# Four decay tables, a table of places and later bias rows in a diffusion trunk

### What does this kernel compute?

```python
def _retention_scores(q, k, log_g):          # six heads, both directions, chunks of 128
    dmat = jnp.where(diff >= 0, jnp.exp(log_g * diff), 0.0)
    return jnp.einsum('bhnid,bhnjd->bhnij', q, k) * dmat
def _layer(x, xc, mod, mod_c, ...):
    sh1, sc1, gt1, sh2, sc2, gt2 = jnp.split(mod, 6, axis=-1)   # mod = silu(c) @ w_ada + b_ada
    h = _rms(x, n1_g) * (1 + sc1) + sh1
    o_a, o_n, o_r = _gqa(...), _neigh_attn(...), _retention(...)
    x = x + gt1 * (concat(head_norm(o_a), head_norm(o_n), head_norm(o_r) * silu(g_r)) * mix_g @ w_out)
    h2 = _rms(x, n2_g) * (1 + sc2) + sh2
    return x + gt2 * _moe(h2)                # softmax router, 1 of 4 groups, top 2 of 16 experts
```

### Which lines change?

Retention keeps four sets of tables and two sets of backward exponentials, in memory that three score buffers and the gain `mix_g` held; nine score buffers are left, and the load of `mix_g` is issued behind the scores and the gates. TensorE transposes the last pair's output ahead of the next pair's scores. Room, tile and row of a place are worked out for the 16 places ahead of the router's result, and each use looks them up. Two bias rows of layer 0 (the one of layer 1) are added ahead of the wait for the ranks, three (one) after the order of the experts, two (none) behind the first transposed tile together with the overflow counts.

```diff
 ADA_ROUTE = [range(14, 17), range(22, 23)]
 ADA_SLOTS = [range(17, 21), range(23, 24)]
+ADA_FIRST_ROWS, ADA_LAST_ROWS = [range(16, 19), range(23, 24)], [range(19, 21), range(24, 24)]
...
-RET_BUFS = 12
+RET_BUFS = 9
...
-        near_tab = [tables_flat[:, 2 * LAGS * i:2 * LAGS * i + LAGS] for i in range(2)]
-        far_tab = [tables_flat[:, 2 * LAGS * i + LAGS:2 * LAGS * (i + 1)] for i in range(2)]
+        row_flat = R2[:].rearrange("p a b -> p (a b)")
+        backward = [(T[:, 6, 0:LAGS], T[:, 7, 0:LAGS]), (R3[:, 0, 0:LAGS], R3[:, 0, HALF:HALF + LAGS])]
+        table_sets = [(flat, 2 * LAGS * i) for flat in (tables_flat, row_flat) for i in range(2)]
+        near_tab = [flat[:, at:at + LAGS] for flat, at in table_sets]
+        far_tab = [flat[:, at + LAGS:at + 2 * LAGS] for flat, at in table_sets]
...
-            if i < 4:
-                return R2[:, i // 2, i % 2 * HALF:(i % 2 + 1) * HALF].rearrange("p (k c) -> p k c", k=2)
-            c0 = (A_K, N_K, N_V, R_K + P)[i // 2 - 2]
+            if i == RET_BUFS - 1:
+                return R2[:, 1, HALF:].rearrange("p (k c) -> p k c", k=2)
+            c0 = (A_K, N_K, N_V, R_K + P)[i // 2]
             return z[:, i % 2 * 2:i % 2 * 2 + 2, c0:c0 + 256]
...
                 scores(0)
                 for pair in range(N_RH // 2):
+                    if pair:
+                        output_transposed(pair - 1)
                     if pair + 1 < N_RH // 2:
                         scores(pair + 1)
-                    if pair:
-                        output_transposed(pair - 1)
...
                     h(j, 0)
                     if j:
                         y(j - 1)
+                    else:
+                        pe.wait_ge(ada_ev, ADA_SLOTS[l][-1] + 1)
                     h(j, 1)
                     if l and j:
                         back(j - 1)
...
                     aT(j)
+                n_ov = overflow_tiles(pe, l)
                 y(TILES[l] - 1)
...
-                pe.wait_ge(ada_ev, ADA_SLOTS[l][-1] + 1)
-                n_ov = overflow_tiles(pe, l)
-                moe(l)
+                pe.wait_ge(ada_ev, ADA_FIRST_ROWS[l][-1] + 1)
+                n_ov = moe(l)
...
                     f, b = 2 * N_RH * l + r, 2 * N_RH * l + N_RH + r
-                    near, far = near_tab[r % 2], far_tab[r % 2]
-                    if r >= 2:
-                        act.wait_ge(rscore_w, ret_job(l, r // 2, 0, 0))
+                    near, far = near_tab[r % 4], far_tab[r % 4]
+                    if r == 1:
+                        act.wait_ge(o_ev, UNITS_BEFORE[l] + len(UNITS[l]))
+                    if r >= 4:
+                        act.wait_ge(rscore_w, ret_job(l, r // 2 - 1, 0, 0))
                     A(near, ahead, ACT.Exp, scale=lg[:, 0, f:f + 1]).then_inc(decay_exp, 1)
                     A(far, lag, ACT.Exp, bias=lg[:, 2, f:f + 1], scale=lg[:, 0, f:f + 1]).then_inc(decay_exp, 1)
-                    if r:
-                        act.wait_ge(w_ready, head)
-                    A(T[:, 6, 0:LAGS], behind, ACT.Exp, scale=lg[:, 1, b:b + 1]).then_inc(decay_exp, 1)
-                    A(T[:, 7, 0:LAGS], lag, ACT.Exp, bias=lg[:, 2, b:b + 1], scale=lg[:, 1, b:b + 1]).then_inc(decay_exp, 1)
+                    if r >= 2:
+                        act.wait_ge(w_ready, head - 1)
+                    behind_exp, lag_exp = backward[r % 2]
+                    A(behind_exp, behind, ACT.Exp, scale=lg[:, 1, b:b + 1]).then_inc(decay_exp, 1)
+                    A(lag_exp, lag, ACT.Exp, bias=lg[:, 2, b:b + 1], scale=lg[:, 1, b:b + 1]).then_inc(decay_exp, 1)
 
...
                 def tables(r):
                     head = l * N_RH + r
-                    near, far = near_tab[r % 2], far_tab[r % 2]
+                    near, far = near_tab[r % 4], far_tab[r % 4]
                     dve.wait_ge(decay_exp, 4 * (head + 1))
-                    link(tt(near, near, T[:, 6, 0:LAGS], ALU.mult))
-                    link(tt(far, far, T[:, 7, 0:LAGS], ALU.add))
+                    link(tt(near, near, backward[r % 2][0], ALU.mult))
+                    link(tt(far, far, backward[r % 2][1], ALU.add))
 
                     tt(near[:, P:2 * P], near[:, P:2 * P], ident, ALU.add).then_inc(w_ready, 1)
                     dve.wait_ge(w_ready, head + 1)
 
...
+            def place_table(l, new):
+
+                table = new(3 * N_EXP)
+                room, tile, row0 = (table[:, i * N_EXP:(i + 1) * N_EXP] for i in range(3))
+                at_least = new(N_EXP)
+                if l == 0:
+                    scalar(room, up, 8.0, ALU.is_lt, 64.0, ALU.mult)
+                    for edge in (3.0, 14.0):
+                        fused(room, scalar(at_least, up, edge, ALU.is_ge), -32.0, room, ALU.mult, ALU.add)
+                    fused(room, scalar(at_least, up, 5.0, ALU.is_ge), 32.0, room, ALU.mult, ALU.add)
+                    scalar(tile, up, -1.0, ALU.mult, 21.0, ALU.add)
+                    link(tt(tile, tile, up, ALU.min))
+                    for edge, add in ((3.0, 3.0), (5.0, -5.0), (8.0, 2.0)):
+                        fused(tile, scalar(at_least, up, edge, ALU.is_ge), add, tile, ALU.mult, ALU.add)
+                    scalar(row0, up, 11.0, ALU.is_ge, 64.0, ALU.mult)
+                    fused(row0, scalar(at_least, up, 14.0, ALU.is_ge), 32.0, row0, ALU.mult, ALU.add)
+                else:
+                    scalar(room, up, 5.0, ALU.is_lt, 32.0, ALU.mult)
+                    fused(room, scalar(at_least, up, 2.0, ALU.is_lt), -32.0, room, ALU.mult, ALU.add)
...
+                return table
...
+                table = place_table(l, new)
                 dve.wait_ge(rt_mm, l + 1)
...
+                for job in ADA_ROUTE[l][:2]:
+                    ada_biased(job)
                 dve.wait_ge(rank_mm, l + 1)
...
-                left, _ = room(place)
+                at_place = by(new(N_EXP * N_EXP), N_EXP)
+                link(tt(at_place, place.unsqueeze(2).to_broadcast(square), up.unsqueeze(1).to_broadcast(square), ALU.is_equal))
+                link(tt(at_place, at_place, table[:, 0:N_EXP].unsqueeze(1).to_broadcast(square), ALU.mult))
+                left = new(N_EXP)
+                link(V.tensor_reduce(left, at_place, X_AXIS, ALU.add))
                 left = fused(left, count, -65.0, left, ALU.add, ALU.subtract)
...
-                lane, tile, row0 = new(uses), new(uses), new(uses)
-                more, last = room(pl)
-                if l == 0:
-                    scalar(tile, pl, -1.0, ALU.mult, 21.0, ALU.add)
-                    link(tt(tile, tile, pl, ALU.min))
-                    at_least = new(uses)
-                    for edge, add in ((3.0, 3.0), (5.0, -5.0), (8.0, 2.0)):
-                        fused(tile, scalar(at_least, pl, edge, ALU.is_ge), add, tile, ALU.mult, ALU.add)
-                    scalar(row0, pl, 11.0, ALU.is_ge, 64.0, ALU.mult)
-                    fused(row0, scalar(at_least, pl, 14.0, ALU.is_ge), 32.0, row0, ALU.mult, ALU.add)
-                else:
-                    scalar(tile, pl, -1.0, ALU.mult, 16.0, ALU.add)
-                    fused(tile, pl, -1.0, tile, ALU.add, ALU.min)
-                    scalar(tile, tile, 0.0, ALU.max)
-                    scalar(row0, pl, 9.0, ALU.is_ge, 64.0, ALU.mult)
-                    link(tt(row0, row0, last, ALU.add))
-                    scalar(last, pl, 1.0, ALU.is_equal)
-                    fused(row0, last, 64.0, row0, ALU.mult, ALU.add)
+                lane = new(uses)
+                use_at = new(uses * N_EXP)
+                link(tt(by(use_at, N_EXP), pl.unsqueeze(2).to_broadcast([P, uses, N_EXP]),
+                        up.unsqueeze(1).to_broadcast([P, uses, N_EXP]), ALU.is_equal))
+                looked = new(3 * uses * N_EXP)
+                link(tt(looked.rearrange("p (a n e) -> p a n e", a=3, e=N_EXP),
+                        by(use_at, N_EXP).unsqueeze(1).to_broadcast([P, 3, uses, N_EXP]),
+                        by(table, N_EXP).unsqueeze(2).to_broadcast([P, 3, uses, N_EXP]), ALU.mult))
+                of_use = reduce(looked, N_EXP, ALU.add)
+                more, tile, row0 = (of_use[:, i * uses:(i + 1) * uses] for i in range(3))
...
+                return lambda: overflow_info(l, new, base, tiles_of, picked)
+
+            def overflow_info(l, new, base, tiles_of, picked):
...
                 xT_moved(0)
+                info()
+                for job in ADA_LAST_ROWS[l]:
+                    ada_biased(job)
                 for j in range(TILES[l]):
+                    if j == TILES[l] - 1:
+                        n_ov = overflow_tiles(dve, l)
...
-                slot_numbers(l, *routing(l))
-                for job in [*ADA_ROUTE[l], *ADA_SLOTS[l]]:
+                info = slot_numbers(l, *routing(l))
+                for job in ADA_FIRST_ROWS[l]:
                     ada_biased(job)
-                n_ov = overflow_tiles(dve, l)
-                moe(l)
+                n_ov = moe(l, info)
                 if l == 0:
...
```

(35 more changed lines are left out.)

### Where does the old version spend its time?

The page is one execution under the profiler, slowest core; times in us unless marked ns, Lnnn a source line. Parts: engine busy times, 40 slices in busy tenths (PEclk is TensorE's granted clock), DMA queues, the critical chain, the costliest instruction groups (busy, mean ns, idle before and its releaser), DMA issues.

```text
span 1307.4 us, 14186 instructions
## 1 busy us (share of the span) xinstructions
PE 1077.5 (82%) x5532; PEld 612.5 (47%) x5532; DVE 513.3 (39%) x1069; ACT 346.7 (27%) x691; POOL 99.9 (8%) x160
## 2 busy tenths in 40 slices
PE   2799999977899599999787369999678498889993
PEld 0387885642346255553332158886435233333331
DVE  2553466654545524330000283466553601211122
ACT  2242227554012023330000263326531100000001
POOL 1100013100101200000000200001000110000000
PEclk9899999988897699999899669999878689999997
DMA  9961329038416799999999561009225199999990
GB/s 324 387 203 65 129 90 313 19 129 287 168 77 224 276 418 386 356 346 420 429 428 424 189 254 49 1 3 350 83 97 208 67 394 428 426 427 427 428 409 34
DMA packets 72810, 332.49 MB, mean 254 GB/s; under 512 B 8052, under 2 KB 10131, under 8 KB 60444
## 3 DMA queue, kind: packets, MB, share of 16 engines
q1 hardware_dynamic: 57888, 284.71, 55.3%
q0 software_dynamic: 13984, 43.90, 9.5%
q10 hardware_dynamic: 864, 2.87, 0.6%
HBM read 321.34 MB, written 17.85 MB: 259 GB/s over the span
## 4 chain that ended last, share of the span: by engine, by line
PE 56%; DMA 21%; DVE 12%; ACT 4%; issue 3%; SPq 2%; POOL 0%; DVEq 0%; POOLq 0%; ACTq 0%
DMA sb_ring<-in_w_exp 19%; PE ps L910 15%; PE ps L839 6%; PE ps L678 5%; PE ps L680 5%; PE ps L679 5%; DVE sb_r L1509 4%; SPq L531 2%; PE ps L744 2%; PE ps L716 2%; DVE sb_z L1509 2%; PE ps L647 2%; PE ps L731 2%; DMA sb_ring<-in_w_ada 2%; PE ps L951 1%
## 5 line engine op out<-in xcount | busy, mean ns | idle before, releaser
L910 PE MATMUL ps<-sb_ring,sb_z 128*32 128x512 f32 (+2 forms) x1344 | 282.5, 620 | 34.1 <-DMA sb_ring<-in_w_exp 29.5
L910 PEld LDWEIGHTS ps<-sb_ring,sb_z 128*32 128x32 f32 (+2 forms) x1344 | 104.1, 137 | 196.6 <-issue 196.2
L678 PE MATMUL ps<-sb_win_hi,sb_h_hi 128*128 128x512 f32 (+3 forms) x368 | 139.9, 380 | 15.3 <-DVE sb_win_lo L1509 13.2
L679 PE MATMUL ps<-sb_win_lo,sb_h_hi 128*128 128x512 f32 (+3 forms) x368 | 138.7, 377 | 0.0
L680 PE MATMUL ps<-sb_win_hi,sb_h_lo 128*128 128x512 f32 (+3 forms) x368 | 138.3, 376 | 0.0
L1509 DVE TENSOR_TENSOR sb_win_lo<-sb_ring,sb_win_hi 128x512 fp32r<-128x512 f32 (+1 forms) x112 | 73.0, 672 | 113.5 <-ACT sb_win_hi L1188 113.4
L951 PE MATMUL ps<-sb_ring,sb_r 128*32 128x512 f32 (+1 forms) x576 | 100.9, 633 | 16.6 <-DMA sb_ring<-in_w_exp 15.9
L1188 ACT ACTIVATE sb_win_hi<-sb_ring 128x512 fp32r<-128x512 f32 (+1 forms) x112 | 67.3, 615 | 136.3 <-PE ps L680 135.9
L839 PE MATMUL ps<-sb_ring,sb_transposed 128*128 128x512 f32 x192 | 86.3, 606 | 7.9 <-DVE sb_r L1509 7.4
L678 PEld LDWEIGHTS ps<-sb_win_hi,sb_h_hi 128*128 128x128 f32 x368 | 70.6, 192 | 30.9 <-issue 13.8
L623 PE MATMUL ps<-sb_ring,sb_c_col 128*32 128x512 f32 x384 | 59.1, 715 | 29.8 <-DMA sb_ring<-in_w_ada 28.4
(11 more groups left out here) (224 smaller groups left out, 1337.3 us busy)
## 6 DMA issues: line engine op xcount, KB each, us to landing
sb_ring<-in_w_exp SPq DMA_DIRECT2D x96, 2048.0 KB, 17.3
sb_ring<-in_w_ada SPq DMA_DIRECT2D x24, 2048.0 KB, 14.6
sb_ring<-in_w_in SPq DMA_DIRECT2D x10, 2048.0 KB, 20.3
sb_ring<-in_w_out SPq DMA_DIRECT2D x4, 2048.0 KB, 13.8
y_scratch<-in_zeros POOLq DMA_DIRECT2D x11, 512.0 KB, 16.1
y_scratch<-sb_z POOLq DMA_DIRECT2D x11, 512.0 KB, 10.5
sb_z<-mod_scratch POOLq DMA_DIRECT2D x10, 512.0 KB, 5.4
sb_ring<-in_w_in SPq DMA_DIRECT2D x2, 1536.0 KB, 6.9
```

Of the source, the lines that this page charges most:

```text
L678: mm(o, x_hi, w_hi[:, lo:hi], start=(k == 0), stop=False)
L679: mm(o, x_hi, w_lo[:, lo:hi], start=False, stop=False)
L910: last = mm(ps[at, m, :], xgT[n % 2][:, k, at], ring[:, blocks[half] % RING, k * F:(k + 1) * F], start=(k == 0), stop=(k == KD - 1))
```

### How long did it take before?

| what | value |
|---|---|
| median of 3 runs | 1306.39 us (1306.37 to 1307.86) |
| profiled execution, its own time | 1309.19 us |
| its span in the trace | 1307.4 us |
| busy TensorE / VectorE / ScalarE / GpSimd | 1077.5 / 513.3 / 346.7 / 99.9 us |
| moved by DMA | 332.49 MB, 254 GB/s over the span |
| retention, layer 0 and layer 1 | about 259 to 309 us and 925 to 960 us |
| first expert matmul, layer 0 and layer 1 | 451.29 us and 1044.89 us |

### Faster or slower?

Run time stayed within half a per cent, down by 0.33%.

The changed kernel takes 1303.86 us (median of 10 runs, 1300.73 to 1308.26) against 1307.61 us before (median of 10, 1306.37 to 1311.29). The ratio is 0.9967 with a 95% interval of 0.9955 to 0.9979, so it is 0.33% faster, about 4.3 us. The forecast was 1298.3 us with a range from 1294.0 to 1303.5 us: the direction held, the gain is about half, and the time lies just above the range. The forecast started from a median of three runs, 1306.39 us; the ten runs beside the result are 1.2 us above it. The profiled execution took 1303.27 us, with a span of 1301.4 us.

What follows compares the result with a forecast made beforehand. The prediction took two serial chains, retention and routing, not to hide behind TensorE, with layer 0 at DMA speed behind its routing. Terms 4.0 + 0.5 + 2.4 + 1.2 = 8.1 us gave 1298.3 us, range 1294.0 to 1303.5 us.

Steps and rivals of the forecast that it cites:

- Retention of layer 1: Layer 1's retention: with four table sets the last output starts near 950.8 instead of ending at 954.78, 4.0 us gained.
- the new limit was the one named: Layer 1's retention: the third pair still waits on ScalarE for the first pair's output to be copied.
- Retention of layer 0: Layer 0's retention: 0.5 us gained, with nine buffers binding and weight blocks and bias rows interleaving.
- The nine score buffers did bind, as forecast: Layer 0's retention: nine buffers make the second pair's fourth job wait for the first pair's output.
- The lookup in the routing of layer 0: Layer 0's routing: three wide operations, about 1.5 us, replace about 18 short ones of nearly 3.9 us; 2.4 us gained.
- expected to reach the end: Layer 0 behind the routing: it runs at DMA speed there, so all of the 2.4 us should reach the end.
- the overflow counts were taken for covered by the gather: Layer 0's routing: the overflow counts leave a stretch that the gather covers anyway; no term in the sum.
- The routing of layer 1: Layer 1's routing: fewer short operations, a lookup by 16 places costing slightly more than it saves; about 1.2 us net.
- the four steps: The terms for retention and routing in both layers: 4.0, 0.5, 2.4 and 1.2 us, in sum 8.1 us.
- their two terms: The routing terms: 2.4 us for layer 0 and 1.2 us for layer 1.
- The step that failed: Late mix_g load behind two gates: 6 us late in both layers would mean about 4 us lost, 1310 us; slower 0.04.

### Why the forecast had the direction right and twice the gain

The main cause of the measured 0.33% is the shorter routing alone; the gain of retention was spent on waiting for the gain row `mix_g`. With only the routing edits in the kernel before (table of places, moved bias rows, later overflow counts) it took 1303.16 us against 1308.62 us, a ratio of 0.9964; with only the retention edits and the late load the ratio was 1.0000; with both 0.9967. With both, and the gain row replaced by its mean so that nobody waits for the load in the merge, it was 0.9915, or 1297.22 us. The wait therefore costs 0.0052 of the time, 6.8 us. The intervals of the two ratios, combined, leave some 3 to 11 us to it; the changed kernel's trace shows 5.5 and 2.3 us of added waiting ahead of the first merge rows of its two layers, 7.8 us. In the kernel before, with the load moved behind the gates as the only edit, the time rose to 1318.64 us, by 10.2 us.

Step by step:

- Retention of layer 1 was forecast to end 4.0 us earlier: right. Four table sets and two sets of backward exponentials took 4.7 us off the stretch (30.1 to 25.4 us), and the new limit was the one named, ScalarE waiting 5.01 us for the first pair's output.
- Retention of layer 0 was given 0.5 us: too small. The last output started 2.0 us earlier relative to the start of retention (45.1 to 43.2 us). The nine score buffers did bind, as forecast: the fourth product of the second pair waited 4.05 us for TensorE's first output. The gain came from the third pair, whose exponentials no longer waited for a transpose behind the next scores.
- The lookup in the routing of layer 0 was given 2.4 us, 18 short operations of 3.9 us against 1.5 us: near. The 3.9 us took in one operation that stays, so like for like it is 1.70 us in place of 3.88, 2.2 us less. The Trainium skill (VectorE: DVE Perf Modes, section "The TRN2 errata") has (N + 151)/0.96 ns for an addition of two float32 tensors of N columns, by which, as an estimate, 8 columns come to some 166 ns and 384 to some 557 ns. The trace agrees, with 0.17 and 0.56 us. From ranks to token list the stretch fell by 4.0 us (18.7 to 14.7): behind the lookup the token matmuls also took 1.96 us in place of 3.60, at a granted clock of 1.00 in place of 0.52.
- What was saved there was expected to reach the end, because the layer runs at DMA speed behind it, and the overflow counts were taken for covered by the gather. The first holds in the main: the DMA engines were 0.98 busy from 460 to 700 us in both traces, and from ranks to the last expert matmuls the layer is 4.6 us shorter. The second does not hold for TensorE: before, its first expert tile waited until 448.49 us for the bias rows that VectorE adds behind the overflow counts. From ranks to the first expert matmul the stretch fell by 7.2 us (30.2 to 23.0).
- The routing of layer 1 was given 1.2 us, which no row priced: from ranks to token list it was 0.9 us.
- Together the forecast had 8.1 us. Without the wait the chip gives 11.1 us (0.0085 of 1308.62), with an interval from 7.6 to 14.8 us, and the four steps in the traces add up to 11.6 us (4.7, 2.0, 4.0 and 0.9). So the gains were there, and the sum was rather too low. The routing edits alone gave 4.7 us where their two terms came to 3.6.
- The step that failed is the one on the load of `mix_g`. The forecast held it for a remote way to a slower kernel, 6 us late in both layers, inside a chance of 0.04, and put no term for it into the sum. In layer 0 it happened in all three kernels that wait for the late load, with 5.0 to 8.4 us of added waiting. The second set of exponentials lives where the gain row used to lie, so the load can no longer be issued early, and it was put behind both gates, whose turn came at 301.99 us: it was issued at 303.54 us. It landed 11.7 us later; VectorE would have started the merge row at 309.40 us, as the kernel without the wait shows, and started at 315.33. In layer 1 the added wait was 2.3 us in the changed kernel's trace and 0.1 us in that with only the retention edits.

That the load was late is a matter of its place in GpSimd's queue and not of the memory alone. In layer 0 VectorE was done with the exponentials that lie there at 290.90 us, 12.6 us before the load was issued; in between stood the write of a modulation row that waited for VectorE until 301.48 us, and the two gates. As an estimate, with the 11.2 to 14.6 us that the late loads took, a load issued at 290.90 us would land between 302.1 and 305.5 us, in time for 309.40. No run tried it.

The trace of the kernel before already priced the late place. The first gate was issued at 304.30 us and the first merge row started at 312.12 us, 7.8 us later, while the gates took 9.1 us to land. A third load of the same size behind them could not be in time; only a remote case was made of it, not a term of the sum.

The Trainium skill (DMA: Bandwidth & Descriptors, section "Anatomy of one DMA") puts a transfer from GpSimd's queue at about 2 us and its bytes at 436 GB/s, an estimate of 3.2 us for 512 KB. At the early place the trace comes near it, 3.8 us, with the DMA engines 0.13 busy (250 to 265 us of the kernel before). At the late place the traces do not agree: 11.2 to 14.6 us in layer 0, where the DMA engines were 0.97 busy, mostly with weights (303 to 315 us of the changed kernel), and 6.2 to 8.4 us in layer 1. The same page ("Issuing engines are not separate DMA queues") says that transfers of all issuing engines interleave on the same 16 DMA engines, which is in line with these numbers.

What stays open: a place for the second set of exponentials that leaves the early load alone was not tried, nor the load ahead of the gates, nor each of the routing edits by itself.

### What carries over to other kernels?

When a change pays for buffers with memory that a prefetched row held, the prefetch moves from an idle stretch towards its point of use: write its new issue time, its landing time under the traffic of that stretch, and the time of its first reader into the sum as a term of its own. The new issue time follows from what stands ahead of it in its queue as well as from when the memory is free. A load of 512 KB that nobody waited for when it was early took 6.8 us of a 1304 us kernel when it came behind two others in a busy stretch. And a gain on a chain ends at the next thing that joins it, so follow the shortened chain to its next join before adding it up.

### What did the runs show of the hardware that was not expected?

The traces of the kernel before and of the changed one differ by 6.0 us in span, the medians by 3.75 us. Some 2.9 us of that lie in one place, the last 32 expert matmuls of layer 0. The stretch from 719 to 729 us in the kernel before, TensorE alone, with the granted clock as PEclk:

```profile
...
core 0: us, PE busy (x), PEclk, DMA share, GB/s
719.00:729.00 10.00, 9.64 (x32) 0.69 0.38 139
...
```

and in the changed kernel:

```profile
...
core 0: us, PE busy (x), PEclk, DMA share, GB/s
719.00:729.00 10.00, 7.09 (x32) 1.00 0.42 155
...
```

The same matmuls behind nearly the same idle time (2.39 and 2.40 us, for weights) took 10.02 us at a granted clock of 0.69 and 7.09 us at 1.00, the full 2.4 GHz. With the wait for `mix_g` taken out, and with only the routing edits, they took 8.78 us; with only the retention edits 7.09 us. So they do not follow the change, and a single pair of traces holds some 3 us that belong to no part of it. What set the clock there these traces do not show.

The opposite case is the token matmuls of layer 0, with which TensorE builds the token list. Timeline of the kernel before:

```profile
...
436.11 3.60 PE L876 MATMUL ps<-sb_transposed 128*128 128x22 f32 x16 [4.11 <-DVE sb_transposed L1509]
...
```

and of the changed kernel:

```profile
...
438.55 1.96 PE L880 MATMUL ps<-sb_transposed 128*128 128x22 f32 x16 [1.77 <-DVE sb_transposed L1519]
...
```

The stretch from 435 to 440 us, TensorE alone, in the kernel before and then in the changed kernel:

```profile
...
core 0: us, PE busy (x), PEclk, DMA share, GB/s
435.00:440.00 5.00, 3.60 (x16) 0.52 0.05 23
...
```

```profile
...
core 0: us, PE busy (x), PEclk, DMA share, GB/s
435.00:440.00 5.00, 3.23 (x19) 1.00 0.95 403
...
```

After 4.11 us of idleness they took 3.60 us (granted clock 0.52, close to the lower level of 1.2 GHz), after 1.77 us only 1.96 us (1.00). All six traces agree: with the old routing these matmuls waited 4.09 to 4.11 us and took 3.06 to 3.60 us, with the new one they waited 1.77 us and took 1.96 us. So the shorter routing on VectorE brought, beside its own time, another 1.1 to 1.64 us on TensorE.
